# x arrives transposed, in two halves of tokens, and the key products start on the first half

### What does this kernel compute?

```python
ada = jax.nn.silu(c) @ w_ada[l] + b_ada[l]
sh1, sc1, gt1, sh2, sc2, gt2 = [a[:, None, :] for a in jnp.split(ada, 6, axis=-1)]
u = rmsnorm(h, g_mix[l]) * (1.0 + sc1) + sh1          # h is x: 1024 tokens x 1024 features
z = u @ w_in[l]
(qm, km, vm, om, ipre, fpre, q_lat, kv_lat, kr_raw, gate_m, gate_a) = split_cols(z, IN_SIZES)
qk = jax.nn.silu(causal_conv(jnp.concatenate([qm, km], axis=-1), conv_w[l], conv_b[l]))
...
y = jax.nn.sigmoid(gate_m) * y_m + jax.nn.sigmoid(gate_a) * y_a   # mLSTM and latent attention
h = h + gt1 * (y @ w_out[l])
u2 = rmsnorm(h, g_ffn[l]) * (1.0 + sc2) + sh2
h = h + gt2 * ((jax.nn.silu(g_) * up) @ w_ffn_out[l])
return rmsnorm(h, g_final)
```

### What was edited?

The host lays x out transposed (features on the partitions), in two halves of 512 tokens, each of four pieces of 256 features. The turns on TensorE go away. The squares are elementwise (ScalarE, and VectorE for half of the first half) and TensorE sums them over the features. The keys of k = 0 and k = 1 are computed on the first half of the tokens and later on the second; from k = 2 on both halves go together. VectorE scales x by 1/rms and the affine's gain in one operation; ScalarE adds the shift for the high part; VectorE or Pool makes the low part. Pool makes the low parts of u for k = 3, 5, 7 and of the key panels 1 to 3, and the rope angles come behind that.

```diff
+LOAD_X = (*ada(0, 2), P_KM, *ada(2, 2))
+LOAD_KEYS = (*ada(4, 2), P_KM + 1, *ada(6, 4), P_KM + 2, *ada(10, 2), P_KM + 3, *ada(12, 4))
+XPIECES = KT // 2
+PIECES = ((0, 0, 1), (1, 0, 1), (0, 1, 2), (1, 1, 2), *((k, 0, 2) for k in range(2, KT)))
+POOL_LOW = tuple(n for n, (k, _, _) in enumerate(PIECES) if k in (3, 5, 7))
+POOL_PANELS = run(P_KM + 1, 3)
...
         def on_sync(sp):
+            half_of_x(0)
             sp.dma_start(m.ident, io.const[:, K_ID:K_ID + P]).then_inc(const_landed, 16)
...
+            sp.dma_start(m.cols[:, :], io.cols).then_inc(cols_landed, 16)
+            for n in LOAD_X:
+                load(sp, m, n)
+            half_of_x(1)
             for n in LOAD_KEYS:
                 load(sp, m, n)
...
         def on_pool(pool):
+            def u_low(n):
+                k, c = PIECES[n][0], tokens(n)
+                pool.wait_ge(u_wide, sum(i in POOL_LOW for i in range(n + 1)))
+                pool.tensor_tensor(ulo[:, k, c], xs[:, k, c], uhi[:, k, c], ALU.subtract).then_inc(ulo_pool, 1)
+
+            for n, i in enumerate(POOL_LOW):
+                pool.wait_ge(m.w_lo, POOL_PANELS[n])
+                split_lo(pool, m, POOL_PANELS[n])
+                u_low(i)
+
+            pool.wait_ge(u_ready, len(PIECES))
+            low_all_ready(pool)
+            pool.memset(m.vaug[:, :, :, MD:VA], 1.0).then_inc(ready, 1)
+            pool.tensor_tensor(u_late, uhi[:, :, S - HALO:S], ulo[:, :, S - HALO:S], ALU.add).then_inc(late_ready, 1)
...
         def on_act(act):
+            def high_part(n):
+                k, c = PIECES[n][0], tokens(n)
+                act.wait_ge(x_scaled, n + 1)
+                act.activation(uhi[:, k, c], xs[:, k, c], ACT.Identity, bias=aff[:, KT + k:KT + k + 1]).then_inc(u_ready, 1)
+                if n in POOL_LOW:
+                    act.activation(xs[:, k, c], xs[:, k, c], ACT.Identity, bias=aff[:, KT + k:KT + k + 1]).then_inc(u_wide, 1)
+
+            for i in range(2 * XPIECES):
+                half, j = divmod(i, XPIECES)
+                act.wait_ge(x_landed[i], 16)
                 if i >= 2:
...
+                    act.wait_ge(sq_used, i - 1)
+                n = 1 if half == 0 else 2
+                act.activation(squares[:, i % 2, 0:n, :], xs[:, 2 * j:2 * j + n, half * BANK:(half + 1) * BANK], ACT.Square).then_inc(sq_act, 1)
+                if i == 1:
                     act.wait_ge(c_spread, 1)
...
+                if i == XPIECES - 1:
+                    split_hi(act, m, P_KM)
+                    spread(0)
+                    high_part(0)
+                    high_part(1)
+            spread(1)
+            for n in range(2, len(PIECES)):
+                high_part(n)
+                k = PIECES[n][0]
+                if n >= 3 and k in (1, 3, 5):
+                    split_hi(act, m, P_KM + (k + 1) // 2)
...
         def on_dve(dve):
-            def u_low(k):
-                dve.wait_ge(u_ready, k + 1)
-                dve.tensor_tensor(ulo[:, k, :], temp[:, k % 2, :], uhi[:, k, :], ALU.subtract).then_inc(ulo_ready, 1)
+            def scaled(n):
+
+                k, c = PIECES[n][0], tokens(n)
+                dve.wait_ge(rms_wide, PIECES[n][2])
+                dve.wait_ge(aff_ready, 2 * k + 2)
...
+                dve.scalar_tensor_tensor(out=xs[:, k, c], in0=xs[:, k, c], scalar=aff[:, k:k + 1], in1=rms[:, c], op0=ALU.mult, op1=ALU.mult).then_inc(x_scaled, 1)
+
+            def u_low(n):
+                k, c = PIECES[n][0], tokens(n)
+                dve.wait_ge(u_ready, n + 1)
+                dve.scalar_tensor_tensor(out=ulo[:, k, c], in0=xs[:, k, c], scalar=aff[:, KT + k:KT + k + 1], in1=uhi[:, k, c],
+                                         op0=ALU.add, op1=ALU.subtract).then_inc(ulo_ready, 1)
...
+            mean_square(0)
+            dots(0, 2)
+            affine(0)
+            scaled(0)
             low(P_KM, 1)
...
             u_low(0)
...
+            dots(2, 2)
             affine(1)
...
+            scaled(1)
+            u_low(1)
+            mean_square(1)
+            scaled(2)
+            scaled(3)
+            u_low(2)
+            for n in range(4, len(PIECES)):
+                k = PIECES[n][0]
+                dots(2 * k, 2)
+                affine(k)
+                scaled(n)
+                if n - 1 not in POOL_LOW:
+                    u_low(n - 1)
+            if len(PIECES) - 1 not in POOL_LOW:
+                u_low(len(PIECES) - 1)
...
         def on_pe(pe):
+            def sum_squares(i):
+
+                half, j = divmod(i, XPIECES)
...
+                for k in range(2):
+                    for t in range(4):
+                        mm = pe.matmul(banks(m, 2 * t + 1)[:, half:half + 1], squares[:, i % 2, k, t * P:(t + 1) * P], m.ones[:, 0:1],
+                                       start=j + k == 0, stop=j == XPIECES - 1 and k == 1)
+                mm.then_inc(sq_used, 1)
...
-            for t in range(NC):
-                turn(t)
-                if t % 2:
-                    spread_rms(t // 2)
-            for k in range(KT):
-                if k % 2 == 0:
+            for i in range(XPIECES):
+                sum_squares(i)
+            spread(0)
+            for n, (k, first, last) in enumerate(PIECES):
+                if n == 0:
+                    panel_ready(pe, m, P_KM)
+                    pe.wait_ge(c_ready, 2)
+                elif k % 2 == 0 and k:
                     panel_ready(pe, m, P_KM + k // 2)
-                pe.wait_ge(ulo_ready, k + 1)
+                if n == 1:
+                    sum_squares(XPIECES)
+                elif n == 2:
+                    for i in range(XPIECES + 1, 2 * XPIECES):
+                        sum_squares(i)
+                    spread(1)
+                    pe.wait_ge(rms_wide, 2)
+                low_ready(pe, n)
                 for t in range(4):
-                    for half in range(2):
+                    for half in range(first, last):
                         mm = keys(t, half, k)
```

More of the change, by code:

```diff
@@ L178, in landed @@
     slot, turn, _ = WHERE[n]
-    eng.wait_ge(m.raw_landed[slot], 16 * (turn + 1))
+    earlier = 1 if RAW + XP <= slot < RAW + XP + 2 * XPIECES else 0
+    eng.wait_ge(m.raw_landed[slot], 16 * (turn + earlier + 1))
 def whole(n):
@@ L267, in stage_project @@
         aff = alloc("aff", [P, 2 * KT])
+        rms = m.lat[:, :, :].rearrange("p t n -> p (t n)")[:, 0:S]
         pos_i = alloc("pos_i", [P, NC], I32)
@@ L274, in stage_project @@
         sq = alloc("sq", [P, 2, QR])
+        squares = temp.rearrange("p s (k n) -> p s k n", k=2)
         rot = m.gos[:, :].rearrange("p (a t n) -> p a t n", a=4, t=NC)
         u_late = m.u_late
-        crow = conv[0:1, 1, CONV:CONV + D]
-        xs = kn(m.arena[:, 0:NC * D], NC)
+        crow = m.gsig[0:1, 0:D]
+        xs = kn(m.arena[:, 0:KT * S], KT)
         cols_landed, const_landed, rows_landed = sem("cols_landed"), sem("const_landed"), m.rows_landed
         pos_landed = sem("pos_landed")
-        x_landed = [sem(f"x_landed{i}") for i in range(4)]
+        x_landed = m.raw_landed[RAW + XP:]
         c_landed = sem("c_landed")
         c_sig, c_sil, c_spread, c_ready = sem("c_sig"), sem("c_sil"), sem("c_spread"), sem("c_ready")
-        sq_done, rms_ready, rms_spread, rms_wide = (sem(n) for n in ("sq_done", "rms_ready", "rms_spread", "rms_wide"))
+        sq_act, sq_dve, sq_used = (sem(n) for n in ("sq_act", "sq_dve", "sq_used"))
+        ms_ready, rms_ready, rms_spread, rms_wide = (sem(n) for n in ("ms_ready", "rms_ready", "rms_spread", "rms_wide"))
         ready = sem("pool_ready")
-        xt_scaled = sem("xt_scaled")
-        x_turned, u_ready, ulo_ready = sem("x_turned"), sem("u_ready"), sem("ulo_ready")
+        x_scaled, u_ready, u_wide, ulo_ready, ulo_pool = (sem(n) for n in ("x_scaled", "u_ready", "u_wide", "ulo_ready", "ulo_pool"))
         aff_ready, b_ready = sem("aff_ready"), sem("b_ready")
@@ L296, in stage_project, with tokens, low_ready, low_all_ready @@
         ql_sq, ql_rms = sem("ql_sq"), sem("ql_rms")
+        def tokens(n):
+            return slice(PIECES[n][1] * BANK, PIECES[n][2] * BANK)
+        def low_ready(eng, n):
+            mine = sum(i in POOL_LOW for i in range(n + 1))
+            if n in POOL_LOW:
+                eng.wait_ge(ulo_pool, mine)
+            else:
+                eng.wait_ge(ulo_ready, n + 1 - mine)
+        def low_all_ready(eng):
+            eng.wait_ge(ulo_ready, len(PIECES) - len(POOL_LOW))
+            eng.wait_ge(ulo_pool, len(POOL_LOW))
         def on_sync(sp):
             sp.dma_start(csil[0:1, :], io.c).then_inc(c_landed, 16)
+            def half_of_x(half):
+                for j in range(XPIECES):
+                    sp.dma_start(xs[:, 2 * j:2 * j + 2, half * BANK:(half + 1) * BANK], io.xt[half, j]).then_inc(x_landed[half * XPIECES + j], 16)
+            half_of_x(0)
             sp.dma_start(m.ident, io.const[:, K_ID:K_ID + P]).then_inc(const_landed, 16)
[L301 to L307, removed]
```

(108 more changed lines are left out.)

23 lines of the change are left out of this document (1 added, 22 removed).

### What does the profiler show before the change?

One profiled execution on the slowest core, in us unless ns is written; L12 is line 12 of the kernel. 1 busy time (PEld: TensorE's weight loads), 2 busy tenths in 40 slices (PEclk: granted clock), 3 DMA queues, 4 the chain that ended last, 5 costly groups with the idle time before them and its releaser, 6 DMA issues. The chain is left out here.

```text
span 432.1 us, 5018 instructions; the slowest of 8 cores (428.9 to 432.1 us)
## 1 busy us (share of the span) xinstructions
PE 374.5 (87%) x1810; PEld 302.6 (70%) x1810; DVE 272.8 (63%) x408; ACT 226.9 (53%) x356; POOL 43.3 (10%) x48
## 2 busy tenths in 40 slices
PE   5847999999989999898769995794967999999993
PEld 2736888899989965466468774673745888887882
DVE  1489998565377003342113897349678999998984
ACT  3546553671492244246541653083374988887771
POOL 0203943000110000002420000000000000000000
PEclk9986999999999999999869999698798999999998
DMA  7999986401498768482503934269998899999951
GB/s 197 318 344 287 294 242 201 141 2 50 123 273 244 249 175 304 131 273 68 145 0 109 318 108 157 87 204 312 331 306 308 245 335 337 341 311 325 341 199 49
DMA packets 26956, 94.90 MB, mean 220 GB/s; under 512 B 3186, under 2 KB 3314, under 8 KB 26932
## 3 DMA queue, kind: packets, MB, share of 16 engines
q1 hardware_dynamic: 26932, 94.59, 69.0%
HBM read 94.06 MB, written 0.52 MB: 219 GB/s over the span
## 5 line engine op out<-in xcount | busy, mean ns | idle before, releaser
L225 DVE TENSOR_TENSOR wlo<-xraw,whi 128x1024 fp32r<-128x1024 f32 x54 | 64.9, 1222 | 14.3 <-ACT whi L218 14.3
L218 ACT ACTIVATE whi<-xraw 128x1024 fp32r<-128x1024 f32 x54 | 55.9, 1058 | 14.1 <-PE ps L242 13.7
L240 PE MATMUL ps<-whi,uhi 128*128 128x296 f32 (+1 forms) x128 | 40.9, 320 | 1.1 <-DVE wlo L225 1.1
L241 PE MATMUL ps<-wlo,uhi 128*128 128x296 f32 (+1 forms) x128 | 40.7, 318 | 0.0
L242 PE MATMUL ps<-whi,ulo 128*128 128x296 f32 (+1 forms) x128 | 40.7, 318 | 0.0
L225 DVE TENSOR_TENSOR wlo<-raw,whi 128x1024 fp32r<-128x1024 f32 (+1 forms) x32 | 38.1, 1203 | 2.4 <-ACT whi L218 2.3
L218 ACT ACTIVATE whi<-raw 128x1024 fp32r<-128x1024 f32 (+1 forms) x32 | 33.1, 1044 | 10.5 <-DMA raw<-in_panels 5.3
L240 PE MATMUL ps<-whi,u2hi 128*128 128x512 f32 x88 | 36.3, 413 | 1.2 <-DVE u2lo L1347 0.7
L242 PE MATMUL ps<-whi,u2lo 128*128 128x512 f32 x88 | 35.1, 399 | 0.0
L241 PE MATMUL ps<-wlo,u2hi 128*128 128x512 f32 x88 | 35.1, 399 | 0.0
L210 DVE SCALAR_TENSOR_TENSOR raw<-raw,csil 128x1024 f32<-128x1024 f32 x27 | 32.9, 1245 | 2.2 <-DMA raw<-in_w_ada 2.0
(11 more groups left out here) (285 smaller groups left out, 787.5 us busy)
## 6 DMA issues: line engine op xcount, KB each, us to landing
xraw<-in_panels SPq DMA_DIRECT2D x54, 512.0 KB, 10.3
raw<-in_panels SPq DMA_DIRECT2D x42, 512.0 KB, 9.7
raw<-in_w_ada SPq DMA_DIRECT2D x27, 512.0 KB, 6.0
xp<-in_panels SPq DMA_DIRECT2D x16, 512.0 KB, 6.4
xp<-in_w_ada SPq DMA_DIRECT2D x11, 512.0 KB, 6.3
xraw<-in_w_ada SPq DMA_DIRECT2D x10, 512.0 KB, 8.6
arena<-in_x SPq DMA_DIRECT2D x4, 1024.0 KB, 11.7
xp<-in_panels SPq DMA_DIRECT2D x3, 444.0 KB, 6.2
```

What stands on the lines that cost most here:

```text
L218: act.activation(m.whi[:, nth(n) % SLOTS, 0:width(n)], raw(m, n), ACT.Copy).then_inc(m.w_hi, 1)
L225: dve.tensor_tensor(m.wlo[:, nth(n) % SLOTS, 0:width(n)], raw(m, n), m.whi[:, nth(n) % SLOTS, 0:width(n)], ALU.subtract).then_inc(m.w_lo, 1)
L240: pe.matmul(out, lhs[0], rhs[0], start=start, stop=False)
L241: pe.matmul(out, lhs[0], rhs[1], start=False, stop=False)
```

### How fast was the old version?

| | before |
|---|---|
| time, median of 2 runs | 435.22 us |
| the profiled execution's own time | 433.84 us |
| its span (slowest core; all cores 428.9 to 432.1) | 432.1 us |
| busy: PE, PEld, DVE, ACT, POOL | 374.5, 302.6, 272.8, 226.9, 43.3 us |
| moved by DMA | 94.90 MB, mean 220 GB/s |
| DMA in the first eight slices of 10.8 us | 197 318 344 287 294 242 201 141 GB/s |

### What was predicted before the run?

The opening was taken to be bound by TensorE's wait for VectorE's first low part, later products following the keys. Keys ending at 71 save 9 us, less 2 of stalls: 7 of 435.2, so 428 us, with 420 to 437 holding 8 times in 10.

### Did it help?

The kernel now needs 5.9% more time.

The changed kernel takes 461.22 us (median of 11 runs) against 435.41 us (median of 10 runs of the kernel before): 1.0586 times as long, with a 95% interval of 1.0571 to 1.0602. That is 25.8 us slower; the forecast was 428.

What follows compares the result with a forecast made beforehand.

Steps and rivals of the forecast that it cites:

- squares, means, spread and scaling put its first product near 32: Opening, second half of x: landing near 25.5 us, first key product near 32; 168 matmuls from there end at 71.
- the eight turns that TensorE loses: Opening: eight turns on TensorE and their eight scalings leave the path, with the wait for all 4 MB of x.
- the first half-piece starts near 20: Opening, first half of x: loads here by about 15 us, some 5 us more of work, then key products start.
- 5.2 us against TensorE's 5.5: Key products, per k: VectorE's two dots, scaling, affine and mostly a low part take 5.2 us, TensorE's products 5.5.
- I count 2 us of stalls: Key products: stalls from VectorE's added work and Pool's slowing of it take 2 us off the 9 us saved.
- dot products that were a tenth slower: VectorE beside Pool: a dot product takes 1430 ns with one slot, beside 1292; the sign that Pool slows VectorE.
- mostly a low part: VectorE's work per k: the last term, 0.7 us, for the low part that VectorE makes for most pieces.
- The other side: Opening: Pool's six large operations slow VectorE, every low part is late, keys end at 83 instead of 80: 438 us.

### Why was the prediction wrong?

**What bounds the stage.** The prediction said that the opening waits for the first low parts of u, and that whatever the key products finish earlier or later, the rest follows. That held. In the kernel before, in the changed one and in six variants of it, the time is 353 to 355 us more than the start of the latents, the group of products behind the keys.

**The main cause, and the step that failed: "squares, means, spread and scaling put its first product near 32".** This is the step from the landing of the second half of x to that half's first key product. It was priced at 6.5 us, and the product came at 55.73 us. The prediction named the eight turns that TensorE loses (64 products of 128x128 blocks), and gave no price to what it gets instead. Before, ScalarE's square of a tile with tokens on the partitions gave the sum over the features along with it. With features on the partitions the sum runs across partitions, and TensorE makes it in 128 fp32 products of one column. They took 13.8 us for the first half and 1.95 + 7.32 us for the second. In the second half they are also split around the first half's key products, so the second mean comes at 48.98 us. These sums are the main cause of the slowdown: with 7 of the 64 kept for each half, and nothing else changed, that mean came at 33.80 us and the kernel took 445.4 instead of 461.2 us. The latents began 15 to 16 us earlier, of the 26 us.

**The order for the second half.** It belongs to the same step. ScalarE's squares of the second half stand behind the high parts of the first half's pieces, and begin at 34.3 us. With the sums of both halves and both means formed ahead of the first key product, all sums kept, the second half's sums began at 24.29 instead of 35.40 us, and the kernel took 454.5 us. With few sums in either order the two kernels took 447.0 and 445.4 us. So the early start on half of the tokens, the purpose of the change, cost about 6 us because of the sums and gained only some 1.5 us with few of them. In the variant with both means first and few sums, the last piece of x landed at 27.5 us and the first key product came at 38.0. So even then the step from landing to product took 10.5 us, not 6.5.

**The price of such a product.** The trace of the kernel before had a row near it, the turns, and the trace after has the sums (group, busy us and mean ns; PEld is the weight load):

```profile
L662 PE MATMUL ps<-const,arena 128*128 128x128 f32 x64 | 12.6, 368 | 4.2 <-DVE arena L508 3.2 <-DMA arena<-in_x 1.0
L662 PEld LDWEIGHTS ps<-const,arena 128*128 128x128 f32 x64 | 10.8, 194 | 6.7 <-issue 6.2 <-DMA arena<-in_x 0.5
```

```profile
L702 PE MATMUL ps<-ones,conv 128*128 128x1 f32 x128 | 23.1, 316 | 0.1
L702 PEld LDWEIGHTS ps<-ones,conv 128*128 128x128 f32 x128 | 23.0, 283 | 2.2 <-issue 1.5 <-ACT conv L415 0.5
```

The 64 turns, each with a 128x128 fp32 weight load and 128 columns, kept TensorE busy for 12.6 us, and the sums are twice as many. The sums' weight loads fill 23.0 of their 23.1 us: one column instead of 128 saves little, because each sum still loads its weights. Two stretches of the trace after give the price at either clock (window, length, busy us of PE and PEld, granted clock, DMA share, GB/s):

```profile
41.60:43.60 2.00, 1.97 (x19) 1.97 (x18) 1.00 0.00 0
...
46.00:49.00 3.00, 2.95 (x14) 2.86 (x14) 0.50 0.00 0
```

At a granted clock of 1.00 (2.4 GHz) 19 took 2.0 us, 0.105 each; at 0.50 (1.2 GHz) 14 took 3.0 us, 0.214 each. The Trainium skill, on the page "TensorE: Matmul & The Clock Gate", section "LDWEIGHTS (loading the stationary operand)", puts a weight load at its columns divided by 1.2, in ns, 107 ns for 128 columns. The stretch at full clock agrees with its 105 ns; at the lower clock it took twice that. The other way to form such a sum, with the ones as the weights and the squares streamed, was not tried.

**The same step, for the first half: "the first half-piece starts near 20".** It started at 30.32. The sums account for 7.3 us of it: with few of them it started at 23.02. The other 3 us are the chain behind the mean, which takes 7.9 us from the mean to the product. The prediction gave some 5 us to the dot products, scaling, high and low part, and left out Pool's power (1.94 us), the spread (2.05) and a copy (0.60). The second half goes through this chain again (48.98 to 55.73).

**VectorE's supply: per k "5.2 us against TensorE's 5.5", and "I count 2 us of stalls".** VectorE's work per k, a tile of 128 features, was listed rightly, the 2 us were far too few. The 168 key products from the second half's first one on lost 12.6 us against their pace of 0.233 us; the 192 of the kernel before lost 1.9. Of the 12.6 us, 6.1 are waits for low parts, and 6.5 are products at a granted clock of 0.50, which TensorE had from 55.7 to 61, from 69 to 72 and from 96 to 99 us. The prediction gave this clock no price. Two reasons for the waits were measured. The first is the order: VectorE runs its program in sequence, and the dot products of k = 2 and 3 stood behind the second mean. It idled 13.8 us there with landed data. As a dot frees the slot for a later load, the loads stopped too: 0 GB/s in the slice from 46 to 57 us. With six dot products ahead of that mean, and nothing else changed, the 168 products took 42.3 us instead of 51.8, and the kernel 453.3 us. This overlaps with the sums and does not add to them: with few sums and the six dot products ahead, it took 443.4 us, 2 us less than with few sums alone.

The second is Pool. The prediction read Pool's cost from dot products that were a tenth slower. In fact an operation of VectorE on 128 numbers that meets Pool's waits for Pool's end: 2.20 and 2.45 us instead of 0.16 and 0.21, and one dot product took 3.38 us. The Trainium skill, on the page "SBUF — State Buffer", section "Who interferes with whom", says that a VectorE instruction with two SBUF inputs contends with a GpSimd instruction that reads SBUF, and that the port pair which they share is an exclusive lock. The trace agrees: both operations end with Pool's, at 72.1 and 74.5 us. With all of Pool's part given back to VectorE the blocking was gone, the kernel took 458.1 us (456.3 to 459.8), and the latents began 5.3 us earlier in the mean of the eight cores. So Pool's help was a loss of some 3 to 5 us, where the prediction's 0.7 us for "mostly a low part" counted it as relief.

**The other side.** The prediction named a way to a slower kernel: Pool's six operations slow VectorE, every low part is late, and the keys end 3 us later. As a mechanism it Of this the blocking is real and the size is near what was measured, but it is a small part of the 26 us and not the main cause., but it is a small part of the 26 us and not the main cause.

**What stays open.** With few sums and the six dot products early, the kernel is still 8 us behind the one before. Its first product for the second half comes at 46.77 us, where all tokens start at 34.84 in the kernel before. How much of this is the mean's longer chain, how much the loads' order, and how much Pool's part, which this kernel still has, was not separated. All three repairs were not tried together.

### What carries over to other kernels?

Turning an operand's layout also turns its reductions: a sum that came free with a square over the free dimension becomes a sum across partitions. Made on TensorE with the squares as the weights, it cost here a weight load for each block of 128x128, 0.105 us at a granted clock of 1.00 and 0.214 at 0.50, though the result had one column. When a kernel splits an input so as to start on half of it, look at what all engines must do for the second half and where that stands in each one's program. An engine that waits for a late value with ready work behind it also holds the buffers of the loads, so put such work ahead of the wait as far as its data has landed.

### What did the hardware show that was not expected?

From 8.4 to 22.4 us the records give TensorE a granted clock of 1.00, yet the one-column products went at 0.216 us, the pace that they had later at a granted 0.50 (0.214), and not the 0.105 us of the stretch 41.6 to 43.6 at 1.00. Ahead of 8.4 us TensorE had done four products. With both means formed first, 64 more went at 0.215 us from 24.3 us on, and the first key products, from 45.6 us on, came about 0.43 us apart, all still recorded at 1.00. So in the opening of these traces the pace of a row is a better witness of the clock than the clock's column.

In the changed kernel the second half's sums kept TensorE busy without a gap from 41.6 to 48.9 us, and in the midst of them, at 44.8 us, its granted clock fell from 1.00 to 0.50. It was still 0.50 when the second half's key products began at 55.73.

A VectorE operation on a single column, 0.16 us by itself, took as long as what was left of Pool's 128x1024 operation, and the next one took the length of Pool's following one. Pool's own low part of u took 3.40 us beside VectorE's dot products and 2.38 us where VectorE left it alone (95.7 us).
